# A shorter lead for the first expert: six chunks instead of eight, with ranking, selection and gathers one body earlier

## The chip, the cores and the metric

One core of one Trainium2 chip runs the kernel. The metric is the device time of one execution in microseconds (us): the median of three runs of the kernel before is 1298.43 us (1297.56 to 1300.79).

## The reference, cut to what matters

Two layers. Each has a mixer (windowed attention in one half of the width, a gated linear recurrence in the other) and a channel mixer. The channel mixer of layer 0 is a dense SwiGLU; that of layer 1 is the part that the change touches, a top-2-of-8 expert SwiGLU over 256 tokens of width 1024, with 3584 hidden columns in each expert:

```python
logits = xf @ router_w                      # 256 x 8
top_vals, top_idx = lax.top_k(logits, 2)
comb = sum(one_hot(top_idx, 8) * softmax(top_vals)[..., None], axis=1)
for e in range(8):
    ye = (silu(xf @ w_gate[e]) * (xf @ w_up[e])) @ w_down[e]
    out = out + comb[:, e:e + 1] * ye
x = layer_norm(ALPHA * x + out, ln2_g, ln2_b)
```

All of it is float32. All weights of all eight experts are read from HBM once.

## The kernel before

**Units and splits.** Weights come as 391 units of 128 x 2048 floats (1 MB) through a ring of 8 staging slots. The SyncE queue (SP, line 510) issues the load of unit k as soon as TensorE has released unit k-8 (`unit_used`). ScalarE rounds each unit to its head (line 643), VectorE subtracts to get its rest (line 1043), and TensorE multiplies head x head, rest x head and head x rest in the fast format (lines 1681 to 1683). The last 336 units are the expert stage: 8 experts of 14 chunks of 256 hidden columns, 3 units a chunk (two for gate and up, one for down).

**Heavy and light experts.** Tokens are gathered to at most 128 slots an expert, by matmuls with a selection matrix `sel`. The experts are ranked by their token counts. Expert places 0, 2, 4, 6 are "heavy": 128 slots, 24 gate and up matmuls and 12 down matmuls a chunk. Places 1, 3, 5, 7 are "light": at most 64 slots, whose head and rest share one stationary tile, so that a chunk takes 16 and 8 matmuls, and one more (`fold`, line 1928) that adds the lower half to the upper, after ScalarE has copied the lower half (line 703). If an expert has too many tokens, a flag makes every engine run the whole stage a second time; with these inputs it does not happen, and each engine takes the `Else` side of its branch.

**The order of the chunks.** The list `ORDER` (lines 70 to 76) holds 112 chunks: the first LEAD chunks of expert 0 alone, then light and heavy chunks in turn, then the last LEAD light chunks alone. `START` and `END` give the place of an expert's first and last chunk.

**The loop.** In step c, TensorE (`experts`, from line 2158) turns the hidden chunk c (`turn_hidden`, line 1936), multiplies gate and up of chunk c+1, does the small extras of step c (scatter of finished experts, `close`, `turn_sel`, `slot_weights`, gathers for later experts), and then multiplies down of chunk c. ScalarE and VectorE have loops of their own, from lines 934 and 1586. VectorE's order in step c is: split of the down unit, rest of the turned chunk c (line 1109; light, line 1482), rests of gathered pieces (line 1498) and other extras of step c-1, the selection if step c has one (line 1472), two splits, the product silu x up of chunk c+1 (`hid`, line 1099), and then `residual` and the parts of `RANKING` for step c.

**The extras and their steps.** Dictionaries map steps to extras. `RESIDUAL`, `TOKENS`, `RANKING`, selections 1 and 2 and the gathers of sets 1 and 2 have steps written as numbers. Everything for later experts is given relative to START and END, and so are `SCATTER` and `CLOSE`. `RANKING` holds, step by step: compare and ranks; half-slot numbers and slot positions ordered by rank; `first_units` (the addresses of the ranked experts' weights, which SP loads into registers ahead of the first unit of expert 1); nothing twice; combination weights by rank (step 5); nothing; `overflow`, which sets the flag (step 7). Selection 1 and the gathers of set 1 make the input of expert place 1; the first gate matmul of that expert waits for all 16 pieces (`xg_ready`, in `experts`: `pe.wait_ge(xg_ready, 2 * KD)`).

**The end.** `close` (steps END of expert 6 + 2 to + 5) puts the residual and experts 5 and 6 into the output banks of PSUM; TensorE then adds expert 7 in `scatter_last`, for which ScalarE makes the weighted heads (`ye_heads`, line 861) and VectorE the rests (line 1529). The last norm follows: statistics (lines 1332, 1336), ScalarE's square root (line 840, whose function needs a table load), and the output (lines 1340, 1342).

Of the kernel before, what the change touches and what calls it, by code (L numbers as in the profile page):

```python
# [42 lines left out]
EXPERTS, D_EXPERT = 8, 3584  # L43
# [23 lines left out]
FLAG_AT = 20  # L67
MOE_CHUNKS = EXPERTS * EXPERT_CHUNKS

LEAD = 8  # L70
HEAVY_LINE = [(2 * n, j) for n in range(PAIRS) for j in range(EXPERT_CHUNKS)]
LIGHT_LINE = [(2 * n + 1, j) for n in range(PAIRS) for j in range(EXPERT_CHUNKS)]
ORDER = HEAVY_LINE[:LEAD]
for _light, _heavy in zip(LIGHT_LINE, HEAVY_LINE[LEAD:]):
    ORDER += [_light, _heavy]
ORDER += LIGHT_LINE[-LEAD:]
START = [ORDER.index((_e, 0)) for _e in range(EXPERTS)]
END = [ORDER.index((_e, EXPERT_CHUNKS - 1)) for _e in range(EXPERTS)]

SELECT = {2: 1, 10: 2}  # L80
GATHER = {3: [(1, 0), (1, 1), (1, 2)], 4: [(1, 3), (1, 4), (1, 5)], 5: [(1, 6), (1, 7)]}
GATHER.update({13: [(2, 0), (2, 1)], 15: [(2, 2), (2, 3)], 17: [(2, 4), (2, 5)], 18: [(2, 6), (2, 7)]})
TURN_SEL, WEIGH = {6: 0, 8: 1}, {9: 0}
for _n in range(1, PAIRS):
# [3 lines left out]
    if _n + 2 < len(SETS):  # L88
        SELECT[_at + 8] = _n + 2
        _at = END[2 * _n - 1] + 1  # L90
        GATHER.update({_at: [(_n + 2, 0), (_n + 2, 1)], _at + 10: [(_n + 2, 6), (_n + 2, 7)]})
        GATHER.update({_at + 2 * _k - 2: [(_n + 2, _k)] for _k in range(2, 6)})
TOKENS = {10: 0, 11: 1}
# [36 lines left out]
def build(nc, t, out):  # L130
    with ExitStack() as ctx:
# [67 lines left out]
        pos = sb("pos", [P, TT, EXPERTS + 1])  # L199
# [17 lines left out]
        pos_by = order_tile("pos_by", [P, TT, EXPERTS])  # L217
# [228 lines left out]
        def down_bank(e):  # L446

            return 2 + 2 * (e % 2)
# [188 lines left out]
        def _(act):  # L637
# [214 lines left out]
            def ye_heads(again, e):  # L852

                act.wait_ge(slot_w_ready, again * PAIRS + e // 2 + 1)
                act.wait_ge(xa_ready, 3)
                for h in range(2):
                    if h == 0:
                        act.wait_ge(ye_ps, again * EXPERTS + e + 1)
                    else:
                        act.wait_ge(unit_used, expert_done(again, e))  # L860
                    act.activation(ye_head[e % 2][:, h * 512:(h + 1) * 512], ps[:, down_bank(e) + h, :], ACT.Copy,
                                   scale=slot_w[:, e:e + 1]).then_inc(ye_h, 1)
# [51 lines left out]
            def experts(again):  # L914
                k0 = UNIT_MOE + again * EXPERTS * EXPERT_UNITS
                g0 = CHUNK_MOE + again * MOE_CHUNKS
                if again:
                    split(k0)
                    split(k0 + 1)
                if again:  # L920
                    for k in range(KD):
                        xg_take(again, 0, k)
                else:
                    xg_gain(again, 0, 0)
                    for k in range(0, KD, 2):
                        if k + 2 < KD:
                            xg_gain(again, 0, k + 2)
                        xg_heads(again, 0, k)
                        xg_heads(again, 0, k + 1)
                split(k0 + 2)  # L930
                split(k0 + 3)
                split(k0 + 4)
                silu(k0 + 2, 1, 1.0 / ALPHA if again else 1.0)
                for c in range(MOE_CHUNKS):
                    if c < MOE_CHUNKS - 1:
                        split(k0 + 3 * c + 5)
                    if light(again, c):
                        hT_light_heads(g0 + c)
                    else:
                        hT_heads(g0 + c, 1, 1)  # L940
                    if c - 1 in TURN_SEL:
                        take_selT(again, TURN_SEL[c - 1])
                    for s, k in GATHER.get(c - 1, ()):
                        if s > 1 or again:
                            xg_take(again, s, k)
                        else:
                            xg_gain(again, s, k)
                            xg_heads(again, s, k)
                    if c in TOKENS and not again:
                        token_heads(TOKENS[c])  # L950
                    if c - 1 in END:
                        ye_heads(again, END.index(c - 1))
                    if c < MOE_CHUNKS - 2:
                        split(k0 + 3 * c + 6)
                        split(k0 + 3 * c + 7)
                    if c < MOE_CHUNKS - 1:
                        scale = 1.0 / ALPHA if scaled(again, ORDER[c + 1][0]) else 1.0
                        if light(again, c + 1):
                            silu_light(chunk_gated(k0, c + 1), c + 1, scale)
                        else:  # L960
                            silu(chunk_gated(k0, c + 1), 1, scale)
                    if c == FLAG_AT and not again:
                        act.wait_ge(flag_ready, 1)
                        more = act.value_load(flag[0:1, 0:1], min_val=0, max_val=1)
                return None if again else more
# [49 lines left out]
            act.activation(esd[:, 0, 0:1], gap[:, 0, 1:2], ACT.Silu)  # L1015
            act.activation(ident_r[:, :], ident[:, HALF_CAP:P], ACT.Copy).then_inc(ident_rounded, 1)
            more = experts(0)
            with act.If(more > 0):
                ye_heads(0, EXPERTS - 1)
                experts(1)  # L1020
                ye_heads(1, EXPERTS - 1)
                for i in range(TT):
                    deviation(3, i)
            with act.Else():
                ye_heads(0, EXPERTS - 1)
                for i in range(TT):
                    deviation(3, i)

# [2 lines left out]
        def _(dve):  # L1031
# [412 lines left out]
            def ordered(dst, src):  # L1444

                then(dve.tensor_copy(dst[:, :, 0:1], src[:, :, 0:1]))
                then(dve.tensor_tensor(by_rank[:, :, :, :],
                                       is_rank[:, :, :].unsqueeze(1).to_broadcast([P, TT, OTHERS, OTHERS]),
                                       src[:, :, 1:EXPERTS].unsqueeze(2).to_broadcast([P, TT, OTHERS, OTHERS]),
                                       ALU.mult))  # L1450
                then(dve.tensor_reduce(dst[:, :, 1:], by_rank[:, :, :, :], AX.X, ALU.add))

            def overflow():
# [5 lines left out]
                then(dve.tensor_tensor(flags[:, 3:4], flags[:, 1:2], flags[:, 2:3], ALU.max))  # L1459
                dve.tensor_scalar(flag[:, :], flags[:, 3:4], float(CAP), None, ALU.is_gt).then_inc(flag_ready, 1)  # L1460

            RANKING = ((compare, ranks), (half_numbers, lambda: ordered(pos_by, pos)), (first_units,), (), (),
                       (lambda: ordered(comb_by, comb[:, :, 1:]),), (), (overflow,))

            def select(again, s):
# [91 lines left out]
            def experts(again):  # L1557
# [28 lines left out]
                for c in range(MOE_CHUNKS):  # L1586
# [15 lines left out]
                    if c - 1 in END:  # L1602
                        ye_rests(again, END.index(c - 1))
                    if c in SELECT:
                        select(again, SELECT[c])
                    if c < MOE_CHUNKS - 1:
# [735 lines left out]
```

## Time and profile before

| | before |
|---|---|
| median of three runs | 1298.43 us |
| profiled execution, its own time | 1297.49 us |
| its span (first to last instruction) | 1295.5 us |
| TensorE, VectorE, ScalarE busy | 1244.4, 1124.6, 965.8 us (96%, 87%, 75%) |
| weight loads issued by SP | 391 of 1 MB, median 7.3 us from issue to landing |
| mean granted TensorE clock | 0.987 of full speed |

Busy time is a share of the whole span, over stages with different limits. In the timeline, a row gives start, duration, engine, line, operation, what it writes and reads, its shape and the count of merged instructions; the brackets at its end hold the idle time of the engine just ahead of it and what ended it. Durations of neighbours overlap, so the price of an instruction in a row of its kind is the distance of the starts.

### The profile page before, as it was taken

To read this page: it belongs to the slowest core of one execution; us is meant where nothing else is said; L and a number is where in the kernel's file an instruction comes from. 1 tells how busy PE (TensorE), PEld (TensorE's weight loads), DVE (VectorE), ACT (ScalarE), POOL (GpSimd) and SP (SyncE) were. 2 spreads that over 40 slices of the span, in tenths; PEclk is the share of its full clock that TensorE was granted. 3 is DMA by queue.
4 is the path that set the end of the run, shared out by engine and by line. 5 is a ranking of instruction groups with operands and counts; after the bars stand their busy time and mean duration, and the time that the engine had idled before them with its cause. 6 is when DMAs were issued, how large, how long until landed. Compare 5 with 4: busy or idle time off the path is not lost.

```text
span 1295.5 us, 16185 instructions
## 1 busy us (share of the span) xinstructions
PE 1244.4 (96%) x6018; PEld 981.2 (76%) x6018; DVE 1124.6 (87%) x1031; ACT 965.8 (75%) x998; POOL 56.8 (4%) x45
## 2 busy tenths in 40 slices
PE   9998999998988999999999999999999999999995
PEld 6886888888976886777777777777777777777663
DVE  6677755548887999999999999999999999999997
ACT  5665344445767788888888888788988888888884
POOL 2000420005100000000000000000000000000000
PEclk8998999999998999999999999999999999999998
DMA  9733564454341989999999999999999999999991
GB/s 350 283 124 120 203 225 183 180 189 153 141 163 73 356 341 402 392 411 400 409 405 425 416 418 409 407 399 407 420 417 424 394 417 402 425 415 426 420 402 75
DMA packets 59764, 421.78 MB, mean 326 GB/s; under 512 B 6896, under 2 KB 7056, under 8 KB 9504
## 3 DMA queue, kind: packets, MB, share of 16 engines
q1 hardware_dynamic: 57440, 413.16, 79.5%
q0 software_dynamic: 1856, 7.37, 1.6%
q8 instruction: 51, 0.84, 0.2%
q14 instruction: 33, 0.27, 0.1%
q10 hardware_dynamic: 384, 0.13, 0.1%
HBM read 418.02 MB, written 2.62 MB: 325 GB/s over the span
## 4 chain that ended last, share of the span: by engine, by line
PE 73%; DVE 13%; DMA 7%; ACT 4%; issue 2%; POOL 0%; SPq 0%; DVEq 0%; POOLq 0%; ACTq 0%
PE ps L1681 16%; PE ps L1683 16%; PE ps L1682 16%; DVE rest L1043 8%; PE ps L1920 6%; PE ps L1918 6%; DMA stage<-units 5%; PE ps L1968 3%; PE ps L1966 3%; ACT head L643 2%; PE ps L1936 2%; PE ps L1928 1%; DMA rel_bias_by_distance<-rb_rows 1%; DMA bias<-rel_bias_by_distance 1%; PE ps L2057 1%
## 5 line engine op out<-in xcount | busy, mean ns | idle before, releaser
L1043 DVE TENSOR_TENSOR rest<-stage,head 128x2048 fp32r<-128x2048 f32 x391 | 896.0, 2316 | 27.5 <-ACT head L643 27.2
L643 ACT ACTIVATE head<-stage 128x2048 fp32r<-128x2048 f32 x391 | 740.6, 1912 | 33.4 <-DMA stage<-units 18.6
L1681 PE MATMUL ps<-head,hT_head 128*128 128x512 f32 x312 | 122.6, 393 | 0.0
L1683 PE MATMUL ps<-head,hT_rest 128*128 128x512 f32 x312 | 122.1, 391 | 0.0
L1682 PE MATMUL ps<-rest,hT_head 128*128 128x512 f32 x312 | 121.9, 391 | 0.0
L1681 PE MATMUL ps<-head,xT_head 128*128 128x512 f32 x240 | 95.9, 400 | 1.6 <-DVE xT_rest L1230 1.0
L1682 PE MATMUL ps<-rest,xT_head 128*128 128x512 f32 x240 | 94.3, 393 | 0.0
L1683 PE MATMUL ps<-head,xT_rest 128*128 128x512 f32 x240 | 94.3, 393 | 0.0
L1681 PE MATMUL ps<-head,xg_even 128*128 128x512 f32 x224 | 90.4, 404 | 0.0
L1918 PE MATMUL ps<-head,xg_odd 128*128 128x512 f32 x224 | 90.3, 403 | 0.0
L1918 PE MATMUL ps<-head,xg_even 128*128 128x512 f32 x224 | 90.3, 403 | 0.0
L1681 PE MATMUL ps<-head,xg_odd 128*128 128x512 f32 x224 | 89.8, 401 | 0.0
L711 ACT ACTIVATE hT_head<-ps 128x256 fp32r<-128x256 f32 (+1 forms) x67 | 27.6, 413 | 82.2 <-PE ps L1936 81.8
L1966 PE MATMUL ps<-head,hT_head 128*128 128x512 f32 x224 | 88.1, 393 | 0.7 <-DVE hT_head L1482 0.7
L1968 PE MATMUL ps<-rest,hT_head 128*64 128x512 f32 x224 | 88.6, 395 | 0.0
L1920 PE MATMUL ps<-rest,xg_even 128*64 128x512 f32 x224 | 88.2, 394 | 0.0
L1920 PE MATMUL ps<-rest,xg_odd 128*64 128x512 f32 x224 | 88.1, 393 | 0.0
L1683 PE MATMUL ps<-head,xg_even 128*128 128x512 f32 x224 | 88.0, 393 | 0.0
L1682 PE MATMUL ps<-rest,xg_even 128*128 128x512 f32 x224 | 87.8, 392 | 0.0
L1683 PE MATMUL ps<-head,xg_odd 128*128 128x512 f32 x224 | 87.5, 390 | 0.0
L1682 PE MATMUL ps<-rest,xg_odd 128*128 128x512 f32 x224 | 87.3, 390 | 0.0
L687 ACT ACTIVATE act_sb<-ps 128x256 f32<-128x256 f32 (+1 forms) x66 | 27.5, 416 | 64.4 <-PE ps L1683 64.4
(299 smaller groups left out, 2013.9 us busy)
## 6 DMA issues: line engine op xcount, KB each, us to landing
stage<-units SPq DMA_DIRECT2D x391, 1024.0 KB, 7.3
ln_rows<-ln_g POOLq DMA_DIRECT2D x4, 512.0 KB, 6.7
ln_rows<-ln_b POOLq DMA_DIRECT2D x4, 512.0 KB, 9.2
rel_bias_by_distance<-rb_rows POOLq DMA_DIRECT2D x1, 1536.0 KB, 12.0
xT_in<-x_channels SPq DMA_DIRECT2D x2, 512.0 KB, 6.8
xa<-x SPq DMA_DIRECT2D x1, 1024.0 KB, 21.7
bias<-rel_bias_by_distance POOLq DMA_DIRECT2D x1, 1024.0 KB, 11.6
out<-xa SPq DMA_DIRECT2D x4, 256.0 KB, 2.0
```

Source lines behind the costliest of these rows:

```text
L643: act.activation(head_of(k), stage[:, k % STAGE_SLOTS, :], ACT.Copy).then_inc(head_ready, 1)
L687: act.activation(act_sb[:, 0:banks, :], ps[:, 0:banks, 0:FC], ACT.Silu, scale=scale).then_inc(act_ready, 1)
L711: act.activation(turned_head(g)[:, :, 0:banks * P], ps[:, bank, :].rearrange("p (k s) -> p k s", k=2)[:, :, 0:banks * P], ACT.Copy).then_i ...
L1043: dve.tensor_tensor(rest[:, k % STAGE_SLOTS, :], stage[:, k % STAGE_SLOTS, :], head_of(k).bitcast(F32), ALU.subtract).then_inc(rest_ready, 1)
L1681: pe.matmul(dst, lhs_head, rhs_head, start=start, stop=False, skip_group_check=True)
L1682: pe.matmul(dst, lhs_head, rhs_rest, start=False, stop=False, skip_group_check=True)
L1683: return pe.matmul(dst, lhs_rest, rhs_head, start=False, stop=stop, skip_group_check=True)
L1918: pe.matmul(ps[:, 0, :], x[:, n, a * CAP:(a + 1) * CAP], wh, start=(n == 0), stop=False, skip_group_check=True)
L1920: last = pe.matmul(ps[0:HALF_CAP, 0, :], x[:, n, a * CAP:a * CAP + HALF_CAP], wr, start=False, stop=False, skip_group_check=True)
L1936: last = pe.transpose(ps[:, bank, f * SEQ + i * P:f * SEQ + (i + 1) * P], hid[:, i, f * P:(f + 1) * P], ident[:, :])
L1966: pe.matmul(ps[:, bank + h, :], turned_light(g)[:, f, :], wh, start=(start and f == 0), stop=False, skip_group_check=True)
L1968: last = pe.matmul(ps[0:HALF_CAP, bank + h, :], turned_light(g)[:, f, 0:HALF_CAP], wr, start=False, stop=(stop and f == 1), skip_group_che ...
```

## The change

LEAD goes from 8 to 6. Selection 1 moves from step 2 to step 1, the gathers of set 1 from steps 3, 4, 5 to 2, 3, 4. The four parts of ranking up to the ordered positions all run in step 0, and `first_units` in step 1. ScalarE's heads of the last expert, until now the first call on either side of its branch, are called once ahead of it.

```diff
-LEAD = 8
+LEAD = 6
...
-SELECT = {2: 1, 10: 2}
-GATHER = {3: [(1, 0), (1, 1), (1, 2)], 4: [(1, 3), (1, 4), (1, 5)], 5: [(1, 6), (1, 7)]}
+SELECT = {1: 1, 10: 2}
+GATHER = {2: [(1, 0), (1, 1), (1, 2)], 3: [(1, 3), (1, 4), (1, 5)], 4: [(1, 6), (1, 7)]}
...
             more = experts(0)
+            ye_heads(0, EXPERTS - 1)
             with act.If(more > 0):
-                ye_heads(0, EXPERTS - 1)
                 experts(1)
...
             with act.Else():
-                ye_heads(0, EXPERTS - 1)
                 for i in range(TT):
...
-            RANKING = ((compare, ranks), (half_numbers, lambda: ordered(pos_by, pos)), (first_units,), (), (),
+            RANKING = ((compare, ranks, half_numbers, lambda: ordered(pos_by, pos)), (first_units,), (), (), (),
                        (lambda: ordered(comb_by, comb[:, :, 1:]),), (), (overflow,))
```

## Rows read from the trace of the kernel before

**Rows 1.** Windows: stretch, its length, busy us of each engine, clock, DMA share, GB/s.
```profile
426.00:479.00 53.00, 53.00 (x255) 44.15 (x254) 50.05 (x56) 40.98 (x45) 0.00 (x0) 1.00 0.90 344
480.00:520.00 40.00, 37.27 (x170) 27.60 (x169) 39.83 (x42) 34.04 (x32) 1.10 (x2) 1.00 1.00 398
1140.00:1230.00 90.00, 86.74 (x386) 64.80 (x384) 87.46 (x63) 78.92 (x69) 0.00 (x0) 1.00 1.01 420
1232.00:1264.00 32.00, 31.76 (x132) 20.78 (x132) 28.69 (x21) 25.93 (x25) 0.00 (x0) 1.00 1.01 400
```

**Rows 2.** TensorE's timeline, turns 1, 2, 4 to 8 and a light gate matmul.
```profile
424.49 0.38 PE L1936 MATMUL ps<-ident,hid 128*128 128x128 f32 x2
...
432.92 0.38 PE L1936 MATMUL ps<-ident,hid 128*128 128x128 f32 x2
...
451.25 0.38 PE L1936 MATMUL ps<-ident,hid 128*128 128x128 f32 x2
...
461.14 0.38 PE L1936 MATMUL ps<-ident,hid 128*128 128x128 f32 x2
...
470.55 0.38 PE L1936 MATMUL ps<-ident,hid 128*128 128x128 f32 x2
...
479.26 0.38 PE L1936 MATMUL ps<-ident,hid 128*128 128x128 f32 x2
479.40 0.48 PE L1918 MATMUL ps<-head,xg_even 128*128 128x512 f32 x1
...
486.35 0.38 PE L1936 MATMUL ps<-ident,hid 128*128 128x128 f32 x2
```

**Rows 3.** VectorE's timeline while the first expert leads.
```profile
423.64 2.29 DVE L1043 TENSOR_TENSOR rest<-stage,head 128x2048 fp32r<-128x2048 f32 x1
...
431.15 0.22 DVE L1417 TENSOR_SCALAR upper<-slots 128x128 f32<-128x128 f32 x1
...
432.52 2.29 DVE L1043 TENSOR_TENSOR rest<-stage,head 128x2048 fp32r<-128x2048 f32 x1
...
435.06 0.28 DVE L1472 TENSOR_SCALAR sel<-half_slots,pos_by 128x128 fp32r<-128x128 f32 x1
...
435.78 4.49 DVE L1043 TENSOR_TENSOR rest<-stage,head 128x2048 fp32r<-128x2048 f32 x2
...
458.87 1.22 DVE L1520 TENSOR_TENSOR xa<-xa,ln_rows 128x1024 f32<-128x1024 f32 x1
...
472.81 4.49 DVE L1043 TENSOR_TENSOR rest<-stage,head 128x2048 fp32r<-128x2048 f32 x2
...
485.74 0.41 DVE L1099 TENSOR_TENSOR hid<-act_sb,ps 64x256 f32<-64x256 f32 x1
...
489.30 0.28 DVE L1482 TENSOR_TENSOR hT_head<-ps,hT_head 128x128 fp32r<-128x128 f32 x1
```

**Rows 4.** TensorE's timeline, turns 93, 103, 105, 109 and 111.
```profile
1141.65 0.38 PE L1936 MATMUL ps<-ident,hid 128*128 128x128 f32 x2
...
1216.06 0.38 PE L1936 MATMUL ps<-ident,hid 128*128 128x128 f32 x2
...
1231.92 0.41 PE L1936 MATMUL ps<-ident,hid 128*128 128x128 f32 x2 [0.15 <-DVE hid L1098]
...
1264.10 0.41 PE L1936 MATMUL ps<-ident,hid 128*128 128x128 f32 x2
...
1277.57 0.41 PE L1936 MATMUL ps<-ident,hid 128*128 128x128 f32 x2
```

**Rows 5.** ScalarE's timeline at the end.
```profile
1280.90 1.26 ACT L861 ACTIVATE ye_head_odd<-ps,slot_w 128x512 fp32r<-128x512 f32 x2 [2.61 <-issue]
1282.19 1.28 ACT L840 ACT_TABLE_LOAD   x1
1285.16 0.29 ACT L840 ACTIVATE sd<-mv,eps 128x1 f32<-128x1 f32 x1 [1.69 <-DVE mv L1336]
```

**Rows 6.** TensorE's timeline, the first matmul of the last down.
```profile
1278.72 0.47 PE L1966 MATMUL ps<-head,hT_head 128*128 128x512 f32 x1 [0.74 <-DVE hT_head L1482]
```

## The prediction

> **What bounds the kernel now.** I call the three-unit pieces of the expert stage bodies: body c runs from TensorE's turn of hidden chunk c (line 1936) to the turn of chunk c+1; "turn c" below is that moment. I read the engine windows first [rows 1]. From 426 to 479 us, where expert 0 runs alone, TensorE is busy for the whole 53 us and the weight stream moves only 344 GB/s. In steady state (1140 to 1230) the stream moves 420 GB/s at a share of 1.01 while TensorE and VectorE are both at 96 to 97%: three resources are within a few per cent of each other and the stream is the slowest. Between them lies 480 to 520, where VectorE is busy for 39.83 of 40 us: there it binds, since it still has ranking, residual, selection and token work to do beside its three weight splits per body. So the question for every part of the change is which of the three ends last in its stretch.
>
> The turns give the price of a body, read off TensorE's timeline as differences [rows 2, 4]. Heavy body with heavy successor: 432.92 - 424.49 = 8.43 us, pure TensorE. With three gathered pieces it is 461.14 - 451.25 = 9.89, with two it is 470.55 - 461.14 = 9.41. Five pairs light and heavy without gathers: (1216.06 - 1141.65) / 5 = 14.88 a pair, the stream's pace. The last two bodies take 1277.57 - 1264.10 = 13.47. The four bodies before them are dearer, (1264.10 - 1231.92) / 4 = 8.05 each: each carries a `close`, one identity product and four selection matmuls behind the gate matmuls, and in such a body TensorE is full (31.76 of 32 us from 1232 to 1264 [rows 1]).
>
> **The change, part by part.** Compare by body number. The order of heavy and light differs in two places only: chunk 6 becomes light, chunk 105 becomes heavy. The extras with fixed numbers (residual, overflow, tokens, selection 10) stay where they are; those tied to START and END move with their expert.
>
> *Start (ranking and selection a body earlier).* VectorE finishes `compare, ranks` at 423.64, where its next split starts [rows 3]. It now first does `half_numbers, ordered(pos_by)`, which took 432.52 - 431.15 = 1.37: 425.01. Then one split (2.20; two took 4.40 from 435.78 on), the rest of turned chunk 1 (0.34), the selection (435.78 - 435.06 = 0.72), two splits (4.40): the product of chunk 2 starts at 432.67. A turn comes 0.61 or a little more after the start of a product that binds it (485.74 to 486.35 for chunk 8), so turn 2 is at 433.3 to 433.4 instead of 432.92: +0.43. TensorE's own matmuls cover the rest of the 2.09 added; without that cover it would cost all of it. `first_units` (three instructions, 0.6 us by an estimate from the five that took 1.37) moves too. SP's register loads, which wait for it, stand in the queue ahead of the first light unit, fetched two bodies sooner: that issue waits for the release of the eighth unit before it, in body 2, near 438; the ranks are there near 433.6. The loads delay one issue, with the slots full of landed units (share 0.90 [rows 1]): cost 0; if the ranks came last, each us would delay the stream by one.
>
> *Pieces a body earlier.* TensorE's gathers are the same eight; bodies 2, 3, 4 now take 9.89, 9.89, 9.41. Turn 5 = 433.35 + 29.19 = 462.54 (before 461.14).
>
> *The wait that gets short.* Before, the last two pieces were gathered in body 5, split beside body 6, and the first light gate matmuls (which wait for all 16 xg_ready) stood in body 7: a whole body of cover. Now they are gathered in body 4 and needed at the head of body 5; the cover is gone. VectorE's order is split, rest of turned chunk 5, then the two pieces. In the trace of before the second of these ends where the next split starts, 472.81 - 470.55 = 2.26 us after its turn [rows 2, 3]; put at turn 5 that is 464.8. VectorE's own queue gives slightly more: from turn 4 (462.54 - 9.41 = 453.13) three pieces done 2.9 later (the 2.26 and one more piece at 0.6), two splits, product, residual 1.25 (the row of 458.87), split: 464.2, then 0.34 and twice 0.2: 465.0. TensorE would have started at 462.54 + 0.14, so it stands for 2.3 us. Behind the waiting matmul stand gate_up of chunk 6, down of chunk 5, the fold, and their unit_used, so three slots for the stream (SP's queue) come 1 to 2.5 us later. Bounds: 1.9 (VectorE idle, ScalarE's turned heads and two pieces at 0.6 alone in the way) to 3 (a split more in front).
>
> *Light chunk at 6.* From the first light gate matmul to the next turn it took 486.35 - 479.40 = 6.95, so turn 6 = 472.0. Product 6 then starts at 471.4, and VectorE binds: 0.34 + ordered(comb), three of the kind of the five above, 0.8 + split 2.20 + light rest 0.20 + 4.40: product 7 at 479.3, turn 7 at 479.9 (before 479.26). Then 0.34 + residual 1.25 + 2.20 + 0.34 + 4.40: product 8 at 487.8, turn 8 = 488.5 (before 486.35). Next 0.34 + overflow (six one-column instructions, about 1.0) + split 2.20: rest of turned chunk 8 at 491.4, where before stands 489.30. So at chunk 8, the same chunk in both orders, the new kernel is **2.1 us late**: the 2.5 us of TensorE time that a light chunk saves buys nothing, because the residual and the overflow count that the 8.43 us bodies used to hide now lie in VectorE-bound bodies.
>
> *How much is carried.* Up to 520 VectorE stays the bound and carries it all. After that the stream binds. Its position depends on the slots released: the down of body 6 ends just ahead of turn 7, at about 479.7 against 479.2, so the stream itself may be only 0.2 to 0.5 us late, and TensorE and VectorE, at 96 to 97% [rows 1], win back some 0.3 us a pair until they meet it. Bounds +0.2 and +2.1; I take **+1.2**, the middle, as both mechanisms have rows.
>
> *End of the expert line.* All events tied to expert 6's end move by two: `close` now stands in bodies 107 to 110 instead of 105 to 108. The new bodies 103 to 110 are the old 101 to 108 with the same work; the old 109 and 110, the cheap ones, vanish (-13.47), and one more pair stands in the middle (+14.88): **+1.4**. Bounds: a pair at 14.6 gives +1.1; at 15.4, if extras fall in it, +1.9.
>
> *Heads ahead of the branch.* ScalarE starts the last expert's heads at 1280.90, after 2.61 us of "issue" [rows 5], while their first half was ready when the fourth down matmul ended: 1278.72 + 0.3 for the first start and 2 x 0.23 + 0.40 for the rest, 1279.9 [rows 6]. Hoisted, the halves run 1279.9 to 1280.6 and, after the last matmul at 1280.8, to 1281.5 instead of 1282.2: -0.6. But the branch now stands between them and the table load: 1281.5 + 2.6 + 1.28 = 1285.4, and the deviation, which started at 1285.16 and could start at 1284.5, waits for that. **+0.3**; bounds -0.6 (a branch of 1.7 or less, hidden) and +0.3.
> The Trainium skill weighs in here. Its page "Advanced Engine Details and Errata", section Control Flow Timing, gives about 108 ns for a compare-and-branch; by that the hoist would find no 2.6 us to move and the term would be about 0. Its page "Runtime: NRT & Kernel Launch", section Instruction fetch mechanics, says that a taken branch to a target outside the fetched window must wait for a fetch of the instructions; the 2.61 us of this trace agree with that one, and its effect speaks against the hoist, since the fetch is only moved behind the heads.
>
> Sum: +1.2 + 1.4 + 0.3 = +2.9 us on the profiled execution's 1297.49, so 1300.4. The median of the shown runs, 1298.43, lies 0.94 above that execution; so **1301.3 us**.
>
> **The rivals.**
> *A: the new order pays as it reads.* Two heavy bodies at 8.43 and two light ones with `close` at about 8.05 become two pairs of 14.88: 2 x (8.43 + 8.05 - 14.88) = -3.2, with -0.6 from the hoist: 1294.6 by the median. For it: the lead's stream at 344 GB/s [rows 1]. Against it: VectorE with its extras binds as soon as a light chunk frees TensorE (39.83 of 40 us [rows 1]), and the cheap bodies at the end are the ones that go.
> *B: slower, all of the lag is carried.* Place: bodies 5 to 8. The wait for the pieces (2.3) and the VectorE-bound bodies 6 to 8 give +2.1 at chunk 8. It decides if after 525 us TensorE (gathers in bodies 13 to 18) and VectorE bind rather than the stream, so that nothing is won back. With the pair at 15.4: +2.1 + 1.9 + 0.3 = +4.3: 1302.7, slower by over 0.3%.
> *C: the stream decides alone.* It is 0.2 us late at chunk 8, everything else is slack, and the branch is short: +0.2 + 1.1 - 0.6 = +0.7: 1299.1.
>
> **How the numbers follow.** About 0.3% (3.9 us) is what a measurement of this kernel can tell from no change: under 1294.5 counts as faster, over 1302.3 as slower. My forecast 0.49, A 0.14, B 0.25, C 0.12. A gives half of its chance to faster; the forecast's upper edge lies near the bound and gives 0.05 to slower: faster 0.08, same 0.62, slower 0.30. The range goes from 1295.5 (A's own 1294.6 is left out) to 1305 (B with a piece wait of 3 us and the runs' own spread, 1297.56 to 1300.79).
>
> **What would show it.** Right: in the new profile TensorE stands some 2.3 us at the first light gate matmul (line 1918) waiting for the pieces' rests (line 1498); turn 5 at about 462.5 and turn 8 near 488.5; VectorE without idle time from turn 6 to 520; the last `close` in body 110 with that body at about 8.05; on ScalarE the heads at 1280 by the old clock, and "issue" of 2.6 us in front of the table load. Wrong: turn 8 before 486.4 with the stream over 400 GB/s from 465 on (A); or a last-two-bodies time near 13.5 (the `close` costs nothing there); or the "issue" time staying ahead of the heads.

## The result, and the profile after

| | before | after |
|---|---|---|
| median of 11 runs | 1297.59 us (1294.86 to 1300.79) | 1301.84 us (1297.00 to 1304.82) |
| profiled execution, its own time | 1297.49 us | 1304.82 us |
| its span | 1295.5 us | 1302.8 us |

The ratio of the two kernels is 1.0024, 95% interval 1.0013 to 1.0036: the change costs 3.1 us (1.7 to 4.7). The difference of the two medians is 4.25 us. I quote microseconds below as the ratio times the median of before. The profiled execution of after is the slowest of its 11 runs, 3.0 us over its median, so what its trace shows more than before's is not all the change; I say where that matters.

Windows of the kernel after (columns as in [rows 1]), first the three long stretches that answer to [rows 1], then four of 2 us around the wait for the pieces:

```profile
426.00:479.00 53.00, 50.79 (x235) 41.11 (x235) 46.85 (x49) 39.43 (x44) 0.00 (x0) 0.97 0.87 324
480.00:520.00 40.00, 37.56 (x170) 27.41 (x168) 39.79 (x42) 33.81 (x31) 1.10 (x2) 1.00 1.00 392
1140.00:1230.00 90.00, 88.00 (x394) 66.63 (x393) 87.13 (x61) 77.64 (x67) 0.00 (x0) 1.00 1.01 421
...
463.00:465.00 2.00, 0.01 (x1) 0.00 (x0) 2.00 (x5) 1.90 (x6) 0.00 (x0) 1.00 0.71 176
465.00:467.00 2.00, 1.96 (x6) 1.34 (x7) 2.00 (x1) 1.50 (x1) 0.00 (x0) 0.68 1.03 438
467.00:469.00 2.00, 2.00 (x6) 1.31 (x6) 2.00 (x2) 0.65 (x1) 0.00 (x0) 0.50 0.01 4
469.00:471.00 2.00, 2.00 (x10) 1.48 (x9) 0.39 (x1) 1.68 (x2) 0.00 (x0) 0.97 0.87 242
```

Read the first three against [rows 1]. In the lead TensorE now has 2.2 us without work and the stream moves 324 GB/s instead of 344. From 480 to 520 VectorE binds as before (39.79 of 40 us). In steady state nothing has changed: 421 GB/s at a share of 1.01. The short windows show the hole: 2 us in which TensorE did nothing while VectorE and ScalarE were full. Behind it the granted clock is 0.68 and then 0.50, which is 1.2 of the 2.4 GHz, and then 0.97.

TensorE's timeline of the kernel after. The turns (line 1935) are those of chunks 1, 2, 5, 6, 8, 107, 109, 110 and 111; line 1917 is the light gate matmul, line 2117 the first matmul of the last `close`:

```profile
424.67 0.38 PE L1935 MATMUL ps<-ident,hid 128*128 128x128 f32 x2
...
433.42 0.41 PE L1935 MATMUL ps<-ident,hid 128*128 128x128 f32 x2 [0.18 <-DVE hid L1098]
...
462.63 0.38 PE L1935 MATMUL ps<-ident,hid 128*128 128x128 f32 x2
...
465.04 0.50 PE L1917 MATMUL ps<-head,xg_even 128*128 128x512 f32 x1 [2.03 <-DVE xg_even L1497]
...
467.20 0.63 PE L1917 MATMUL ps<-head,xg_even 128*128 128x512 f32 x1
...
468.06 0.63 PE L1917 MATMUL ps<-head,xg_even 128*128 128x512 f32 x1
...
473.40 0.38 PE L1935 MATMUL ps<-ident,hid 128*128 128x128 f32 x2
...
489.62 0.41 PE L1935 MATMUL ps<-ident,hid 128*128 128x128 f32 x2 [1.21 <-DVE hid L1098]
...
1253.07 0.41 PE L1935 MATMUL ps<-ident,hid 128*128 128x128 f32 x2 [0.22 <-DVE hid L1097]
...
1269.17 0.41 PE L1935 MATMUL ps<-ident,hid 128*128 128x128 f32 x2
...
1277.21 0.41 PE L1935 MATMUL ps<-ident,hid 128*128 128x128 f32 x2
...
1281.15 1.02 PE L2117 MATMUL ps<-xa,ident 128*128 128x512 f32 x2
...
1285.26 0.41 PE L1935 MATMUL ps<-ident,hid 128*128 128x128 f32 x2
```

Against [rows 2]: chunk 2 is 0.50 us later than before, chunk 5 by 1.49, chunk 8 by 3.27. A part of each (0.18) is that this execution was already later at chunk 1. The wait of 2.03 us stands at the first light gate matmul, and the one it waits for is the rest of a gathered piece. Against [rows 4]: the four bodies from 107 to 110 now take (1285.26 - 1253.07) / 4 = 8.05 us each, every one of them with a `close` in it, and the last two of the kernel take 1285.26 - 1269.17 = 16.09 instead of 13.47.

VectorE's timeline around the hole, of the kernel after (line 1042 is a split, 1108 the rest of a turned chunk, 1497 the pieces' rests):

```profile
462.09 2.29 DVE L1042 TENSOR_TENSOR rest<-stage,head 128x2048 fp32r<-128x2048 f32 x1
464.30 0.42 DVE L1108 TENSOR_TENSOR hT_rest<-ps,hT_head 128x256 fp32r<-128x256 f32 x1
464.63 0.35 DVE L1497 TENSOR_TENSOR xg_even<-xg_sum,xg_even 128x64 fp32r<-128x64 f32 x2
...
472.62 0.41 DVE L1098 TENSOR_TENSOR hid<-act_sb,ps 64x256 f32<-64x256 f32 x1 [3.23 <-ACT act_sb L705]
```

TensorE was ready at 462.63 + 0.38. VectorE was then 0.9 us into a split, and had the rest of chunk 5 and two pieces to do. The last row is one consequence: VectorE itself then stood 3.23 us, until the light product's factors were there. In e8, which had the same wait but not the slow clock, VectorE stood 1.68 us there. From 473.4 us, turn 6, to 480 it is busy for 6.53 of 6.60 us. ScalarE's end (line 861 the weighted heads, line 840 the square root):

```profile
1287.70 0.69 ACT L861 ACTIVATE ye_head_odd<-ps,slot_w 128x512 fp32r<-128x512 f32 x1 [1.71 <-PE ps L1967]
1288.55 0.69 ACT L861 ACTIVATE ye_head_odd<-ps,slot_w 128x512 fp32r<-128x512 f32 x1 [0.16 <-PE ps L1967]
...
1291.30 1.28 ACT L840 ACT_TABLE_LOAD   x1 [2.07 <-issue]
1292.60 0.29 ACT L840 ACTIVATE sd<-mv,eps 128x1 f32<-128x1 f32 x1
```

Against [rows 5]: the heads now wait for TensorE and not for "issue", the "issue" time stands in front of the table load, and the deviation waits for the load, not for VectorE. From turn 111 to the heads it was 1280.90 - 1277.57 = 3.33 us and is 1287.70 - 1285.26 = 2.44. From turn 111 to the end of the span it was 17.93 and is 17.54.

### The profile page after: what moved, and what is told of

The parts are those of the page before. It is cut to its first block, busy times and chain, and to the rows that moved or that the text cites. A ratio compares the mean times of both kernels' runs of the same rounds, so it can differ in the third digit from the quotient of the medians.

```text
span 1302.8 us, 16184 instructions
## 1 busy us (share of the span) xinstructions
PE 1246.9 (96%) x6018; PEld 982.6 (75%) x6018; DVE 1124.8 (86%) x1031; ACT 967.0 (74%) x998; POOL 56.8 (4%) x45
## 3 DMA queue, kind: packets, MB, share of 16 engines
q0 software_dynamic: 1856, 7.37, 1.6%
## 4 chain that ended last, share of the span: by engine, by line
PE 70%; DVE 16%; DMA 7%; ACT 4%; issue 2%; POOL 0%; DVEq 0%; SPq 0%; POOLq 0%; ACTq 0%
PE ps L1680 15%; PE ps L1682 15%; PE ps L1681 15%; DVE rest L1042 10%; PE ps L1917 5%; PE ps L1919 5%; DMA stage<-units 5%; PE ps L1967 2%; PE ps L1965 2%; PE ps L1935 2%; ACT head L643 2%; PE ps L1927 1%; DMA rel_bias_by_distance<-rb_rows 1%; DMA bias<-rel_bias_by_distance 1%; PE ps L2056 1%
```

## The experiments

Theory T is the prediction's: the start costs some 2 us in bodies 5 to 8, part of it is carried, the `close` in the last bodies costs 1.4, the hoist 0.3. Its rival is B, everything is carried. In the recorded expectations of e1, e5 and e6 "T" stands for a loss that is carried whole, which in the prediction is B; their "R" has it taken back. A third reading came from the trace: the clock behind the wait. In the table the profiled executions are laid on each other at their own turn 1; each number is the time from there to the turn of the chunk named.

| kernel | 5 | 6 | 8 | 13 | 20 | 104 | 111 | 111 to end |
|---|---|---|---|---|---|---|---|---|
| before | 36.65 | 46.06 | 61.86 | 103.43 | 158.32 | 799.20 | 853.08 | 17.93 |
| after | 37.96 | 48.73 | 64.95 | 106.57 | 161.33 | 804.88 | 860.59 | 17.54 |
| e1 | 38.01 | 46.53 | 62.97 | 104.58 | 159.33 | 801.49 | 856.59 | 17.61 |
| e2 | 37.93 | 47.15 | 63.38 | 105.00 | 159.73 | 801.63 | 856.74 | 17.58 |
| e3 | 37.97 | 46.38 | 62.14 | 103.53 | 158.29 | 800.20 | 854.08 | 17.59 |
| e4 | 36.60 | 46.00 | 61.76 | 103.35 | 158.08 | 801.44 | 855.35 | 17.66 |
| e5 | 36.57 | 45.97 | 67.61 | 109.01 | 163.77 | 803.31 | 857.20 | 17.90 |
| e6 | 36.60 | 45.99 | 61.75 | 103.34 | 158.13 | 804.19 | 858.08 | 17.63 |
| e7 | 36.60 | 45.99 | 61.75 | 103.35 | 158.12 | 799.53 | 850.26 | 17.60 |
| e8 | 37.96 | 47.17 | 63.40 | 105.02 | 159.79 | 800.40 | 851.26 | 17.43 |
| e9 | 36.60 | 46.00 | 61.76 | 102.32 | 157.11 | 796.62 | 850.53 | 17.79 |
| e10 | 38.01 | 46.53 | 62.98 | 103.56 | 158.36 | 801.33 | 856.43 | 17.51 |
| e11 | 36.58 | 45.97 | 61.73 | 103.33 | 158.11 | 799.91 | 851.51 | 17.68 |
| e12 | 36.61 | 46.00 | 61.76 | 102.32 | 157.07 | 800.32 | 851.93 | 17.68 |

Two things to see before the single runs. Up to chunk 20 kernels with the same code there agree within 0.13 us at chunk 8 (61.73 to 61.86 in seven of them) and 0.24 at chunk 20, but for after with its slow clock, so lags of 1 us are well told in this stretch. From 20 to 104 the same work takes 639.5 to 643.4 us in the eight kernels with a lead of 8 (e6, with its delay in this stretch, is left out), and 640.6 to 643.6 in the five with 6. So one trace tells nothing of 1 or 2 us in the middle, and after's own 643.55 is at the slow end of a spread that both share.

### e1: the pieces one body sooner still

```diff
-GATHER = {2: [(1, 0), (1, 1), (1, 2)], 3: [(1, 3), (1, 4), (1, 5)], 4: [(1, 6), (1, 7)]}
+GATHER = {2: [(1, 0), (1, 1), (1, 2), (1, 3)], 3: [(1, 4), (1, 5), (1, 6), (1, 7)]}
```

> The changed kernel with the eight pieces gathered in bodies 2 and 3, four each, so that none is left for body 4. Theory T (the time comes from the start and is carried whole): the 2.0 us wait at the first light gate matmul and the slow clock behind it go, turn 6 falls from 473.4 to about 469.6, VectorE then binds, turn 8 comes at about 486.0 instead of 489.6, and the whole 3.6 us reach the end: about 1298.2 us by the medians, 0.6 over the kernel before. Rival R (the stream takes back what the start loses, the loss sits in the extras shifted in the middle): turn 8 is as early, but the total falls by 1 us at most, to 1301.

Measured: 1300.77 us (median), ratio 1.0018 (1.0006 to 1.0029), +2.3 us (+0.8 to +3.8). The 1298.2 us that T expected was missed by 2.6, and the gain on after is 0.8 us by the ratios, which their intervals don't tell from nothing. The wait is gone and chunk 6 comes at 46.53, 2.2 us sooner than in after. But chunk 8 is still 1.11 us behind before, where I had expected it ahead. VectorE's timeline of e1 shows why:

```profile
459.88 1.22 DVE L1519 TENSOR_TENSOR xa<-xa,ln_rows 128x1024 f32<-128x1024 f32 x1
461.13 2.29 DVE L1042 TENSOR_TENSOR rest<-stage,head 128x2048 fp32r<-128x2048 f32 x1
463.34 0.41 DVE L1108 TENSOR_TENSOR hT_rest<-ps,hT_head 128x256 fp32r<-128x256 f32 x1
463.68 4.48 DVE L1042 TENSOR_TENSOR rest<-stage,head 128x2048 fp32r<-128x2048 f32 x2
468.08 0.41 DVE L1098 TENSOR_TENSOR hid<-act_sb,ps 64x256 f32<-64x256 f32 x1
```

No gap from the residual to the light product: VectorE, not the pieces, sets this body. The next two bodies are the same: the window from 463 us on, e1's columns as in [rows 1], has VectorE busy for 16.86 of 17 us.

```profile
463.00:480.00 17.00, 15.58 (x71) 11.53 (x70) 16.86 (x16) 13.52 (x13) 0.00 (x0) 1.00 0.96 366
```

The wait was the visible form of a lateness that VectorE has for the most part anyway; taking it away gives 0.4 us at chunk 8 against e2 and e8 (below), not two.

### e2: the wait filled with other matmuls

```diff
                             else:
+                                keep_busy(0, xt_head[:, 0, :], 9)
                                 pe.wait_ge(xg_ready, 2 * KD)
```

> The changed kernel with nine filler matmuls (2.0 us, into a bank that is free there) ahead of the wait for the pieces in body 5; nothing else is moved. Theory T: the wait stays at 2 us in all but TensorE's granted clock stays at 1.00 behind it (0.66 from 465 to 470 in the changed kernel), the first light body falls from 10.8 to about 9.3 us, turn 8 from 489.6 to 488.6 (VectorE binds from there), the total by about 1 us to 1300.8. Rival: the clock falls for another reason (the 64-column and odd shapes that begin there): no change, clock still below 0.8 in 465 to 470.

Measured: 1300.83 us, ratio 1.0022 (1.0012 to 1.0033), +2.9 us (+1.6 to +4.3). The window behind the wait and the first light gate matmul of e2:

```profile
465.00:467.00 2.00, 2.00 (x10) 1.48 (x9) 2.00 (x1) 1.93 (x2) 0.00 (x0) 1.00 0.46 139
```

```profile
462.84 0.50 PE L1917 MATMUL ps<-head,xg_even 128*128 128x512 f32 x1
```

The matmul stands 40.36 us behind turn 1, in after 40.37, so the fill delayed nothing; the clock stays at 1.00 and chunk 6 comes 1.58 us sooner than in after's trace. That is the price of the slow clock at chunk 6. In the medians e2 and after do not differ (0.2 us by the ratios), where some 1 us had been expected, so either after's other runs mostly kept the clock, or the stream gave the loss back; no run here tells the two apart.

### e3 and e4: the two halves of the change

e3 is the kernel after with the old order and the old place of the heads, so only ranking, selection and gathers come sooner. e4 is the kernel before with the heads ahead of the branch.

```diff
-LEAD = 6
+LEAD = 8
...
-            ye_heads(0, EXPERTS - 1)
             with act.If(more > 0):
+                ye_heads(0, EXPERTS - 1)
                 experts(1)
...
```

> LEAD stays 8 and the heads stay in the branches; only ranking, selection 1 and the gathers of set 1 come a body earlier. Theory T: turn 2 is 0.4 to 0.5 late, no wait for the pieces, turn 8 0.3 to 0.5 late (VectorE binds), total 1298.0 against 1297.6 before: same. Rival: the early steps themselves cost (VectorE has a queue there and never wins it back): +1.5 us or more.

> The kernel before with only the last expert's heads hoisted out of ScalarE's branches. By the trace of the changed kernel: from the last turn of a hidden chunk to the end of the span 17.5 us instead of 17.9, so -0.3 to -0.4, total 1297.2. Rival (my prediction): the branch, now ahead of the table load, costs more than it frees: +0.3, 1297.9. The trace decides, the medians are too coarse.

Measured: e3 1297.71 us, ratio 1.0001 (0.9989 to 1.0014); e4 1298.97 us, ratio 1.0003 (0.9991 to 1.0015). Neither is told from no change, and the intervals reach to +1.8 and +1.9 us. e3's 1.32 us at chunk 5 is mostly the gathers' own time, which stands a body sooner: at chunk 6, when before has done its last two pieces too, 0.32 is left, and 0.28 at chunk 8. Its lag is 0.10 at chunk 13 and -0.03 at chunk 20, where after, e1, e2 and e8 are 1.0 to 3.0 late: it is by the turns, not by the totals, that the loss of the start comes with the new order. For the hoist the last column of the table is the better witness: 17.43 to 17.66 in the six hoisted kernels, 17.59 to 17.93 in the other eight, 0.17 less on average. ScalarE's rows at the branch, from e3 and then from e4:

```profile
1281.77 1.26 ACT L861 ACTIVATE ye_head_odd<-ps,slot_w 128x512 fp32r<-128x512 f32 x2 [2.34 <-PE ps L1968]
```

```profile
1285.29 1.28 ACT L840 ACT_TABLE_LOAD   x1 [2.18 <-issue]
```

With the branch ahead of them, the heads start 3.06 to 3.36 us behind turn 111, after 2.34 to 2.63 us without work, whose end two of the eight traces put down to "issue" and six to a down matmul; hoisted, they start 2.43 or 2.44 us behind it. The "issue" time, now behind the heads, is 1.83 to 2.18 us.

### e5 and e6: a delay by itself

The kernel before with 26 matmuls that nobody needs, once in body 6 (e5), once in body 60 (e6):

```diff
                     turn_hidden(g0 + c, 1, 1)
+                    if c == 60 and not again:
+                        keep_busy(0, xt_head[:, 0, :], 26)
```

> The kernel before with 26 filler matmuls (5.9 us of TensorE, nothing else) behind turn 6, in the lead, into a bank free there. Theory T (a lag from the lead is carried whole): the end is 5.9 us later, 1304.3. Rival R (the stream's buffer of eight units and TensorE's slack in the middle take it back): turn 8 is 5.9 late, turn 20 less, the total +3 us or less.

> The same 26 filler matmuls in body 60, where the stream binds. T: carried whole here too, +5.9. R: the stream keeps its pace for as long as it has free slots and in-flight units, TensorE catches up at some 0.3 us a pair within the 44 bodies that follow; the part of the 5.9 us that remains shows how much work the ring buffers: +2 to +4. If this one is taken back and the one in the lead is not, the lead is dearer than the middle, and a lag of the lead has to be paid in full.

Measured: e5 1304.26 us, ratio 1.0036 (1.0018 to 1.0053), +4.7 us (+2.3 to +6.9). e6 1303.13 us, ratio 1.0033 (1.0016 to 1.0050), +4.3 us (+2.1 to +6.5). TensorE's timeline of e6:

```profile
889.01 0.38 PE L1936 MATMUL ps<-ident,hid 128*128 128x128 f32 x2
889.14 6.19 PE L1707 MATMUL ps<-xt_head 128*128 128x512 f32 x26
...
902.46 0.38 PE L1936 MATMUL ps<-ident,hid 128*128 128x128 f32 x2
```

The block takes about 5.9 us of TensorE. In e5's trace the lag behind before is 5.75 at chunk 8, 5.45 at chunk 20 and 4.12 at chunk 111; in e6's it is 4.99 at chunk 104 and 5.00 at 111. Body 60 takes 13.45 us in e6 and 7.53 in before. Of 5.9 us, 4.7 and 4.3 reach the end by the ratios, some three quarters, but the intervals go from 2.1 to 6.9: they take in the whole (T) and 3 us or less (R). What they rule out is that such a delay is absorbed. The lags at turn 111 are single readings, within a spread of 4 us. No difference between the two places is told.

### e7 and e8: no close

`close` returns ahead of its matmuls, in the kernel before (e7) and in the kernel after (e8): both leave the residual and experts 5 and 6 out of the output.

```diff
             def close(again, i, h):
+                if not again:
+                    return
```

> The kernel before without the matmuls of close: the residual and experts 5 and 6 are left out of the output. T: bodies 105 to 108 fall from 8.05 us to the stream's 7.4 to 7.5, 109 and 110 stay near 7.2 and 6.3 or rise to the stream's pace: -2.0 to -2.4 us in all.

> The changed kernel without the matmuls of close (the same part left out). T: bodies 107 to 110 fall from 8.05 us each to 7.45, 7.45, 7.2 and 6.3: -3.4 to -3.8 us, 1.4 more than the same step brings in the kernel before. Rival: the tail is not what close makes it, both kernels gain alike, and their distance stays the whole of what it is with close.

Measured: e7 1295.23 us, ratio 0.9969 (0.9953 to 0.9985), -4.0 us; e8 1297.82 us, ratio 0.9989 (0.9974 to 1.0004), -1.4 us (-3.4 to +0.5). From chunk 104 to 111 it takes 50.73 and 50.86 us in them; with `close` it takes 53.88 in before and 55.71 in after (53.88 to 53.91 in e3 to e6, 55.10 or 55.11 in e1, e2 and e10). So without `close` the two orders have the same tail within 0.13 us, and with it the new order's is 1.2 to 1.8 us longer. The gains themselves were forecast too small: 3.15 us in e7 where 2.0 to 2.4 were expected, and 4.2 to 4.85 in e8 where 3.4 to 3.8 were. In e7 bodies 105 to 108 fall to 7.13 to 7.30 us and not to 7.4 or 7.5. At the start e8 has after's code. Windows of e8 there, and its TensorE timeline there and at turns 109 and 111:

```profile
465.00:467.00 2.00, 1.92 (x8) 1.40 (x9) 2.00 (x2) 1.56 (x1) 0.00 (x0) 1.00 1.02 414
467.00:469.00 2.00, 2.00 (x10) 1.41 (x9) 2.00 (x2) 1.70 (x1) 0.00 (x0) 1.00 0.57 123
```

```profile
465.08 0.50 PE L1917 MATMUL ps<-head,xg_even 128*128 128x512 f32 x1 [2.02 <-DVE xg_even L1497]
...
467.04 0.39 PE L1917 MATMUL ps<-head,xg_even 128*128 128x512 f32 x1
467.49 0.40 PE L1917 MATMUL ps<-head,xg_even 128*128 128x512 f32 x1
...
1262.35 0.41 PE L1935 MATMUL ps<-ident,hid 128*128 128x128 f32 x2
...
1275.97 0.41 PE L1935 MATMUL ps<-ident,hid 128*128 128x128 f32 x2
```

The last two bodies take 1275.97 - 1262.35 = 13.62 us again, as in before [rows 4]. The same wait at the same place, and the clock stays at 1.00. Chunk 8 is then 1.54 us behind before instead of 3.09, and within 0.02 of e2. The difference of e8 and e7 by their ratios is 2.6 us, which is the new order without `close`; after's 3.1 leaves 0.5 for `close`, where the turns say 1.2 to 1.8. With intervals of 3 to 4 us on each ratio the two don't contradict each other; for the size of the tail I trust the turns.

### e9: the overflow count later, on the kernel before

e1 had pointed at the VectorE-bound stretch from 480 to 520. `overflow` is six small instructions there, and its flag is needed only at the end.

```diff
-                       (lambda: ordered(comb_by, comb[:, :, 1:]),), (), (overflow,))
+                       (lambda: ordered(comb_by, comb[:, :, 1:]),), (), (), (), (), (), (), (), (), (), (), (overflow,))
```

> The kernel before with one edit: the six small instructions of overflow (1.0 us of VectorE) move from step 7 to step 16. Theory T (from about turn 6 to 13 VectorE binds, and each us that it does there costs one at the end, less a fifth to a fourth that the middle takes back): turn 13 comes 102.4 us behind turn 1 instead of 103.4, the total falls by 0.7 to 1.0 us. Rival: the stream or TensorE ends last there, turn 13 and the total stay.

Measured: 1296.55 us, ratio 0.9982 (0.9968 to 0.9997), -2.3 us (-4.2 to -0.4). Turns 1 and 13 of e9:

```profile
423.48 0.38 PE L1936 MATMUL ps<-ident,hid 128*128 128x128 f32 x2
...
525.80 0.41 PE L1936 MATMUL ps<-ident,hid 128*128 128x128 f32 x2 [0.54 <-DVE hid L1099]
```

Their distance is 102.32 us, 1.11 less than before: the count's own price, won in the stretch where VectorE binds. e12, with the same edit, reads 102.32 too, and the kernels with the old place of the count 103.33 to 103.43. The total's interval takes in this 1.1; the rest of the 2.3 is not told from noise.

### e10: the new order with both repairs

The kernel after with e1's gathers and e9's place of the overflow count.

```diff
-GATHER = {2: [(1, 0), (1, 1), (1, 2)], 3: [(1, 3), (1, 4), (1, 5)], 4: [(1, 6), (1, 7)]}
+GATHER = {2: [(1, 0), (1, 1), (1, 2), (1, 3)], 3: [(1, 4), (1, 5), (1, 6), (1, 7)]}
...
-                       (lambda: ordered(comb_by, comb[:, :, 1:]),), (), (overflow,))
+                       (lambda: ordered(comb_by, comb[:, :, 1:]),), (), (), (), (), (), (), (), (), (), (), (overflow,))
```

> The changed kernel with the eight pieces in bodies 2 and 3 and overflow in step 16: the lead of six with both of its start costs taken down. T: turn 13 is 103.6 behind turn 1 (104.6 with the pieces alone, 106.6 in the changed kernel's profile, 103.4 before), so only the tail's 1.2 to 1.8 us are left: +1.2 us on the kernel before, 0.9 less than with the pieces alone. If it came out below the kernel before, a lead of six would be worth having at its start, and my account of the tail would be wrong.

Measured: 1299.93 us, ratio 1.0005 (0.9993 to 1.0018), +0.6 us (-0.9 to +2.3). Turn 13 of e10, with turn 1 at 424.56:

```profile
528.12 0.41 PE L1935 MATMUL ps<-ident,hid 128*128 128x128 f32 x2 [0.53 <-DVE hid L1098]
```

528.12 - 424.56 = 103.56, before 103.43, and the kernel can't be told from before. But the late count does not take the new order's lag away, it outweighs it. At chunk 8 e10 is as late as e1 (62.98 and 62.97, before 61.86). The gain comes behind it, and in the old order it is as large: from chunk 8 to 13 it takes 40.58 us in e10 and 40.56 in e9, with the early count 41.61 in e1 and 41.57 in before. The reason is where the count stands. Its first instruction in before, then in after, each behind the product of chunk 8:

```profile
486.07 0.15 DVE L1455 TENSOR_TENSOR by_rank<-is_rank,count 128x7 f32<-128x7 f32 x1
```

```profile
489.40 0.15 DVE L1454 TENSOR_TENSOR by_rank<-is_rank,count 128x7 f32<-128x7 f32 x1
```

The fair comparison is with e9, which has the late count and the old order: e10 is 1.24 us behind it at chunk 13, its tail is 1.2 longer, and in all it is 3.0 us slower by the ratios (1.0005 over 0.9982), so the shorter lead still loses.

### e11 and e12: close taken out of the full bodies

On the kernel before, `close` is cut into its parts: expert 5 and the residual of the second block of tokens move to bodies 93, 95, 97 and 99, and the rest stands in 105 to 110; `close` takes the part as an argument and starts a bank with whichever part comes first. e12 is e11 with e9's late count.

```diff
-CLOSE = {END[EXPERTS - 2] + 2 + _n: divmod(_n, 2) for _n in range(BLOCKS)}
+_at = END[EXPERTS - 2] + 2
+CLOSE = {_at - 12: [("five", 1, 0)], _at - 10: [("five", 1, 1)], _at - 8: [("x", 1, 0)], _at - 6: [("x", 1, 1)],
+         _at: [("x", 0, 0), ("five", 0, 0)], _at + 1: [("x", 0, 1), ("five", 0, 1)],
+         _at + 2: [("six", 1, 0)], _at + 3: [("six", 1, 1)], _at + 4: [("six", 0, 0)], _at + 5: [("six", 0, 1)]}
...
```

> The kernel before with the same matmuls of close in other bodies: those of the second token tile for the residual and expert 5 go one by one into bodies 93, 95, 97 and 99 (its two banks are free by then), the others over bodies 105 to 110, at most 1.3 us in each instead of 1.8 in four. T (close fills TensorE in its bodies, the stream's pace is 7.2 to 7.5): bodies 105 and 106 about 7.6, 107 to 109 about 7.3, 110 about 6.8; 93 to 99 0.1 to 0.3 dearer each; total -1.5 to -2.2 us, near the -3 us of leaving close out. Rival: the ends are bound by the stream, what is taken out of 105 to 108 comes back in 109 and 110: -0.5 us or less.

> Both edits, the spread close and the late overflow, on the kernel before: -2.2 to -3.0 us if they add up, which beats both kernels of this case. If it is no better than the spread alone, what VectorE saves at the start is lost in the middle.

Measured: e11 1296.97 us, ratio 0.9992 (0.9978 to 1.0006), not told from no change; e12 1296.03 us, ratio 0.9979 (0.9966 to 0.9993), -2.7 us (-4.4 to -0.9). Turns 105 to 109 of e11:

```profile
1232.63 0.41 PE L1939 MATMUL ps<-ident,hid 128*128 128x128 f32 x2
...
1240.22 0.41 PE L1939 MATMUL ps<-ident,hid 128*128 128x128 f32 x2
...
1247.79 0.41 PE L1939 MATMUL ps<-ident,hid 128*128 128x128 f32 x2
...
1254.96 0.41 PE L1939 MATMUL ps<-ident,hid 128*128 128x128 f32 x2
...
1262.13 0.41 PE L1939 MATMUL ps<-ident,hid 128*128 128x128 f32 x2
```

The four bodies take 29.50 us, before 32.18 [rows 4]; bodies 109 and 110 take 13.89 in place of 13.47. Bodies 93, 95, 97 and 99, to which parts went, take 7.37, 7.89, 7.80 and 7.78 us, 30.84 in all, against 6.92, 7.17, 7.57 and 7.99, 29.65, before. Whether a part of the gain is paid there is not shown: the same four bodies take 28.86 to 30.54 in the other kernels with the old order and `close` in its old place, and 30.29 in e12. e12 is faster than before and after, and most of that is what e9 gives alone.

## Why the prediction was right or wrong

The kernel was predicted 2.9 us slower and is 3.1 (1.7 to 4.7); the predicted 1301.3 us stands beside a median of 1301.84. The total is right; of its steps, turn 6, the reason for the lag at turn 8 and the hoist are not. Step by step:

*Start, turn 2 and turn 5.* Predicted 433.3 to 433.4 and 462.54, read 433.42 and 462.63. e3 shows the same lag at chunk 5 without the new order (1.32 us), so it belongs to the ranking and the gathers, as worked out.

*The wait.* Predicted 2.3 us, ending at 465.0 by VectorE's queue; read 2.03, ending at 465.04. Right, releaser included.

*Turn 6.* Predicted 472.0, read 473.40. This step failed: it took the light chunk's 6.95 us from a stretch at full clock, and nothing in the sum looked at what the clock does behind a wait. In this execution the matmuls of the light chunk stood 0.43 us apart and not about 0.23, and it cost 1.5 us; in e8, with the same code up to there, it cost nothing, and turn 6 came 47.17 us behind turn 1, where the forecast has 472.0 - 424.49 = 47.51.

*Turn 8, 2.1 us late.* The turns show 1.54 (e8) and 3.09 (after), and up to there the clock is the only difference seen between them. That VectorE holds the new order back is shown by e1: without the wait 1.1 us stay, with VectorE full. The prediction's reason was half wrong. The residual used to be hidden (from 461 to 480 us TensorE is busy for 19.00 of 19.00 in before, VectorE for 17.73) and no longer is. The overflow count was never hidden: it stands behind the product of chunk 8 in both orders, in a stretch where VectorE binds in both, and costs 1.0 to 1.1 us in both (e9, e10). It is no part of the difference.

*How much is carried.* I took 1.2 of 2.1, 57%. e5 and e6 put the share near three quarters, with intervals from 0.36 to more than the whole. The 57% was a middle between two bounds and not worked out, and it is inside these intervals; whether it was too small is not shown. Its second mechanism, that the engines win back 0.3 us a pair, is not what e5's trace shows: 0.3 us from chunk 8 to 20 (6 pairs), 1.3 more up to 104 (42 pairs), hence 0.03 to 0.05 a pair, as far as one trace tells it with a spread of 4 us in the middle.

*Tail, +1.4.* The turns show 1.2 to 1.8, and e7 and e8 show that `close` makes it. The last two bodies' 13.47 became 16.09, body 110 the 8.05 that was forecast.

*Hoist, +0.3.* The heads came 0.9 us sooner after turn 111 than before (0.6 to 0.9 over all the kernels), and the "issue" time went in front of the table load, 2.07 us instead of the 2.6 that I moved. The deviation waits for the load in after, as worked out. This term failed in size and sign: the last column shows the hoisted kernels 0.17 us shorter on average, e4 0.27 shorter than before. What was mis-sized is the branch behind the heads. Put into the prediction's own sum, the 2.07 gives 1281.5 + 2.07 + 1.28 = 1284.9, 0.3 ahead of the old 1285.16.

*The sum.* Start 1.5 to 3.1 us times three quarters, 1.2 to 2.3; tail 1.2 to 1.8; end -0.2: 2.2 to 3.9, beside the measured 3.1. With the start carried whole it is 2.5 to 4.7, so the total does not settle the share either. The forecast had 1.2, 1.4 and 0.3. That they add up so closely is partly luck: the start's lag with the clock kept (1.5, forecast 2.1) was taken too large and the hoist had the wrong sign, while the slow clock was left out and the share was a guess.

*The rivals.* A is out: chunk 8 came late, not early, and the last two bodies were not cheap. C is out: its 0.7 lies below the interval, and its slack is not there: the new order's turns are still 1.0 to 3.0 us late at chunk 20 (after, e1, e2, e8). B stays standing: its mechanism (all of the lag reaches the end) is as near to e5 and e6 as mine, and its +4.3 equals the difference of the medians, but lies near the upper end of the ratio's interval.

*What stays open.* How much of the start's lag reaches the end. Whether the new order also costs something in the middle, by the extras that move against the fixed ones: the five traces with a lead of 6 take 0.8 us more on average from chunk 20 to 104 than the eight with 8, within a spread of 4. How often the clock falls behind the wait. And whether e9 gains anything beyond its 1.1 us.

## What to carry to other kernels

Before you shorten a stretch that looks wasteful, ask which engine sets the pace once it is shorter: here a light chunk brought forward freed TensorE, and VectorE, with its small jobs still at their old steps, took nearly all that it freed. Work that is tied to an event near the end (`close` to the end of expert 6) moves with that event, and in the last bodies there may be no slack left to hide it. Small jobs whose results are needed late belong out of the stretch where their engine binds: one such move gave 1.1 us in its stretch and 2.3 (0.4 to 4.2) in all, where the reordering lost 3.1. And compare a repaired kernel with the old one that has the same repair: e10 beside before looks like a cure, beside e9 it is not one.

## What the runs showed of the hardware

After a wait of 2.03 us, with TensorE busy for 36.82 of the 37 us from 426 to 463 at a clock of 1.00, TensorE's granted clock fell to 0.50, 1.2 GHz, and was back at 0.97 in the window from 469 us on; after a wait of 2.02 us at the same place, in e8, it stayed at 1.00, and so it did in e2 where matmuls filled the wait. So the same wait has two prices: 0.64 us at chunk 6 with the clock kept (e8's 47.17 beside e1's 46.53, since VectorE holds this body back without the wait too), and 1.56 more with the slow clock. The Trainium skill, page "TensorE: Matmul & The Clock Gate", section What's actually happening, says of a kernel's start that the number of matmuls at the slow clock differs from run to run of one kernel. In after and e8, which have the same code up to there, it differs in the middle: slow matmuls behind the wait in the one, none in the other. No run here shows two executions of one kernel.

ScalarE's branch over the second pass shows 2.61 us of "issue" in before [rows 5] and 2.07 in after; behind the heads it is 1.83 to 2.18 in six traces. The Trainium skill, page "Runtime: NRT & Kernel Launch", section Instruction fetch mechanics, as cited in the prediction, has a taken branch wait for its instructions; idle time of this size at the branch agrees with that, though no trace here shows the fetch itself.
